# A two-layer hybrid encoder trunk on 8 cores: which products take split weights, and layer 1's cross-attention values taken after the mixing of memory

**Profile.** How to read it: one execution, slowest core, us unless ns; L and a number is a source line. 1 busy time by engine, 2 the same in 40 slices (tenths; PEclk the granted TensorE clock), 3 DMA queues, 4 the chain that set the end, 5 groups by cost and what they waited for, 6 DMA issues and landing times.

```text
span 497.8 us, 7682 instructions; the slowest of 8 cores (490.4 to 497.8 us)
## 1 busy us (share of the span) xinstructions
PE 457.8 (92%) x2651; PEld 345.8 (69%) x2651; DVE 278.1 (56%) x396; ACT 231.5 (47%) x318; POOL 28.9 (6%) x26
## 2 busy tenths in 40 slices
PE   0988989997999899999999999998999999999994
PEld 0867867787997678886888888644559646566662
DVE  2643999999997887588999978104110010110001
ACT  3559797473345686569878855104101110211100
POOL 0000002217201000000000000100000000000000
PEclk9998999997999999999999999999999997999998
DMA  7999992849629999899799999999999996999991
GB/s 207 277 325 344 325 294 86 218 115 303 233 86 286 306 305 282 232 319 290 219 300 332 336 277 350 336 334 344 338 336 342 334 330 229 286 332 338 329 337 62
DMA packets 21828, 140.04 MB, mean 281 GB/s; under 512 B 2464, under 2 KB 3360, under 8 KB 6048
## 3 DMA queue, kind: packets, MB, share of 16 engines
q1 hardware_dynamic: 21792, 139.57, 87.8%
HBM read 139.30 MB, written 0.26 MB: 280 GB/s over the span
## 4 chain that ended last, share of the span: by engine, by line
PE 70%; DVE 11%; issue 8%; ACT 5%; DMA 4%; SPq 1%; DVEq 0%; POOL 0%; ACTq 0%; POOLq 0%
PE gemm_ps L611 18%; PE gemm_ps L592 10%; PE gemm_ps L594 9%; PE gemm_ps L593 9%; PE gemm_ps L614 7%; DMA w_raw<-in_stream 4%; DVE w_lo L426 4%; PE aux_ps L547 3%; PE gemm_ps L629 3%; ACT w_hi L420 2%; PE aux_ps L898 1%; DVE arena L1539 1%; PE aux_ps L748 1%; PE aux_ps L927 1%; PE gemm_ps L588 1%
## 5 line engine op out<-in xcount | busy, mean ns | idle before, releaser
L426 DVE TENSOR_TENSOR w_lo<-w_raw,w_hi 128x2048 fp32r<-128x2048 f32 (+1 forms) x44 | 95.0, 2172 | 15.9 <-ACT w_hi L420 14.9
L420 ACT ACTIVATE w_hi<-w_raw 128x2048 fp32r<-128x2048 f32 (+1 forms) x44 | 79.1, 1816 | 5.1 <-PE gemm_ps L594 4.6
L592 PE MATMUL gemm_ps<-w_hi,xt_hi 128*128 128x512 f32 x112 | 46.6, 416 | 17.7 <-DVE w_lo L426 14.0
L592 PE MATMUL gemm_ps<-w_hi,a_hi 128*128 128x512 f32 x136 | 54.9, 404 | 2.9 <-DVE a_lo L1640 1.9
L426 DVE TENSOR_TENSOR w_lo<-w_extra,w_hi 128x2048 fp32r<-128x2048 f32 (+1 forms) x24 | 53.7, 2242 | 7.0 <-ACT w_hi L420 7.0
L594 PE MATMUL gemm_ps<-w_hi,a_lo 128*128 128x512 f32 x136 | 53.2, 391 | 0.0
L593 PE MATMUL gemm_ps<-w_lo,a_hi 128*128 128x512 f32 x136 | 53.1, 390 | 0.0
L420 ACT ACTIVATE w_hi<-w_extra 128x2048 fp32r<-128x2048 f32 (+1 forms) x24 | 45.1, 1878 | 3.2 <-PE gemm_ps L594 3.1
L593 PE MATMUL gemm_ps<-w_lo,xt_hi 128*128 128x512 f32 x112 | 44.7, 399 | 0.0
L594 PE MATMUL gemm_ps<-w_hi,xt_lo 128*128 128x512 f32 x112 | 44.6, 399 | 0.0
L592 PEld LDWEIGHTS gemm_ps<-w_hi,xt_hi 128*128 128x128 f32 x112 | 21.8, 195 | 23.6 <-issue 19.3
(11 more groups left out here) (221 smaller groups left out, 732.6 us busy)
## 6 DMA issues: line engine op xcount, KB each, us to landing
w_raw<-in_stream SPq DMA_DIRECT2D x62, 1024.0 KB, 11.7
w_extra<-in_stream SPq DMA_DIRECT2D x34, 1024.0 KB, 10.4
w_pairs<-in_stream SPq DMA_DIRECT2D x24, 1024.0 KB, 24.8
w_raw<-in_stream SPq DMA_DIRECT2D x6, 512.0 KB, 11.3
xt_raw<-in_x_feat SPq DMA_DIRECT2D x4, 512.0 KB, 9.8
arena<-in_x_tok SPq DMA_DIRECT2D x2, 1024.0 KB, 20.1
mem_tok<-in_mem SPq DMA_DIRECT2D x1, 1024.0 KB, 15.0
w_extra<-in_stream SPq DMA_DIRECT2D x2, 512.0 KB, 19.7
```

Source lines behind the costliest of these rows:

```text
L420: nc.scalar.activation(w_hi[:, pair, 0:kt], home(u)[:, 0:kt], ACT.Copy).then_inc(w_hi_ready, 1)
L426: nc.vector.tensor_tensor(w_lo[:, pair, 0:kt], home(u)[:, 0:kt], w_hi[:, pair, 0:kt].bitcast(F32), ALU.subtract).then_inc(w_lo_ready, 1)
L592: nc.tensor.matmul(o, hi(k), w_hi[:, slot, n], start=first, stop=False)
```

**Timings so far.**

| what | us |
|---|---|
| median of 3 runs | 498.79 (496.25 to 499.0) |
| the profiled execution's own time | 499.46 |
| its span, first to last instruction, slowest core (5) | 497.8 |
| spans of the other cores | 490.4 to 497.7 |
| HBM read by the slowest core | 139.30 MB |

**Task.**

```python
for l in range(DEPTH):                                   # DEPTH = 2
    h = rmsnorm(x, norm_mix[l])
    if l % 2 == 0:
        z = h @ even_w_in[e]
        q, fz, iv, g, ga, gg = jnp.split(z, EVEN_SPLITS, axis=-1)
        o_a = hgrn2_mixer(q, fz, iv, g, lb_all[e], hgrn_out_norm[e])     # gated linear recurrence
        o_b = conformer_conv(ga, gg, conv_w[e], conv_b[e], ...)          # 31 taps, LayerNorm, silu
        mix = jnp.concatenate([o_a, o_b], axis=-1) @ even_w_out[e]
    else:
        mix = swa_sink_attention(h, swa_w_qkv[o], ...)                   # windows of 128 keys, ALiBi
    x = x + mix
    x = x + memory_cross_attention(rmsnorm(x, norm_xattn[l]), memn, xattn_w_q[l], xattn_w_kv[l], xattn_w_o[l])
    x = x + swiglu_ffn(rmsnorm(x, norm_ffn[l]), ffn_w_in[l], ffn_w_out[l])
return rmsnorm(x, norm_final)

def memory_cross_attention(h, memn, w_q, w_kv, w_o):
    k, v = jnp.split(memn @ w_kv, 2, axis=-1)            # 4 heads of 256
    s = jnp.einsum('bthd,bmhd->bhtm', q, k) * (X_HD ** -0.5)
    o = jnp.einsum('bhtm,bmhd->bthd', softmax(s), v)
    return o @ w_o
```

**Modification.** In words:
- fz comes in five pieces of 1, 1, 2, 2, 2 row tiles instead of four of 2 (`PIECE_ENDS`).
- q, g, EO0 and EO1 (eight units) are no longer split: PE multiplies them by `direct`. For q and g the left side is `x_own`, the core's own 128 tokens times the norm's gain, a 128x1024 product that POOL makes; the memory's transfer waits for it. The mix is copied once by ACT to `a_full`; DVE's difference goes. `SPLIT_UNITS` counts the 61 units that are left, and ring and slots go by it.
- The statistics of x's tokens are taken in two halves; the row for the lower bound lands after them.
- Levels move one K product later on PE, and DVE's taps are divided otherwise around them.
- Layer 1's V10 and V11 come after K1 in the stream. Instead of multiplying the 256 memory rows by them, the kernel transposes the memory (`memory_turn`, `m_tok`), mixes memory rows by the probabilities (`mixed_memory`), and multiplies the mixed rows, 64 tokens for each of 4 heads, by V1 (`direct` with `by_half`).
- `through_keys` writes 64 x 512 outputs (queries as the stationary side) into `y_z`, and `carried_turn` transposes them.
- Bias and gain rows land once, as 8 x 512, and a product with a 0/1 mask spreads them (`spread_row`). ALiBi is made by POOL of slopes and distances. `late_masks` (448 KB) and `late_rows` (16 KB) stand for 1664 KB.
- FFN hidden rows of layer 0 lie tile by tile, high and low parts side by side (`h_parts`).

The core of the diff:

```diff
-PIECES = 4
+PIECE_ENDS = (1, 2, 4, 6, 8)
+PIECES = len(PIECE_ENDS)
...
-    for u in range(2):
-        for i in range(2):
-            run("V10", i, (u,))
...
-    for u in range(2):
-        for i in range(2):
-            run("V11", i, (u,))
+    run("V10")
+    run("V11")
...
+WHOLE = ("q", "g", "EO0", "EO1")
+SPLIT_UNITS = [u for u in range(FIRST_DIRECT) if SOURCES[u][0] not in WHOLE]
...
+        h_parts = nc.alloc_sbuf_tensor_at("h_parts", [P, HT, 2, P], F32R, offset=arena_at)
+        h_hi, h_lo = h_parts[:, :, 0], h_parts[:, :, 1]
...
             sp.wait_ge(s("xt_lo_ready"), KT)
+            sp.wait_ge(s("own_ready"), 1)
             sp.dma_start(mem_tok[:, :, :, :], a["mem"]).then_inc(s("mem_landed"), 16)
...
-            sp.dma_start(s_alibi, a["alibi"]).then_inc(s("alibi_landed"), 16)
-            sp.dma_start(lev_mask[:, 0:2, :], a["folds"]).then_inc(s("folds_landed"), 16)
+            units("V01", "QKVq0")
+            split_free(sp, LAST_IN_ROWS)
+            sp.dma_start(rows_in, a["late_rows"]).then_inc(s("rows_landed"), 16)
...
-                for c in range(4):
+                for d in range(2):
                     for b in range(2):
-                        for d in range(2):
-                            t = (2 * half + d) * P + b * CHUNK
-                            mm = nc.tensor.matmul(bank[:, c * P + b * CHUNK:c * P + b * CHUNK + CHUNK],
-                                                  w[:, 2 * b + d, c * P:c * P + P], y_qt[:, t:t + CHUNK],
-                                                  start=d == 0, stop=d == 1)
+                        t = (2 * half + d) * P + b * CHUNK
+                        mm = nc.tensor.matmul(bank[CHUNK * b:CHUNK * b + CHUNK, :], y_qt[:, t:t + CHUNK],
+                                              w[:, 2 * b + d], start=d == 0, stop=d == 1)
...
-            gemm("q", 0, x_group(OWN))
+            pe.wait_ge(s("own_ready"), 1)
+            direct("q", 0, own_tokens, fold=False)
...
-            gemm("g", 0, x_group(OWN))
+            direct("g", 0, own_tokens, fold=False)
...
-            gemm("EO0", 0, own, halves("mix_ready"), units=(0,))
+            direct("EO0", 0, both, halves("mix_ready"), units=(0,), fold=False)
...
+                def mixed_memory(half, part):
+
+
                     pe.wait_ge(s("xp_turned"), 2 + half + 1)
+                    bank = aux_ps[2 + part if half == 0 else part]
                     for c in range(4):
-                        k, b = 4 * half + c, c // 2
+                        k = 4 * part + c
                         for m in range(MT):
-                            at = (2 * half + m) * P + b * CHUNK
-                            mm = nc.tensor.matmul(aux_ps[2 + half][:, c * CHUNK:(c + 1) * CHUNK],
-                                                  mem_v[1][:, m, k * P:k * P + P], y_pt[:, at:at + CHUNK],
+                            mm = nc.tensor.matmul(bank[:, c * P:(c + 1) * P], m_tok[:, m, k * P:k * P + P],
+                                                  y_pt[:, half * 256 + m * P:half * 256 + m * P + P],
                                                   start=m == 0, stop=m == MT - 1)
+                    mm.then_inc(s("memory_ps"), 1)
...
+                for half in range(2):
+                    pe.wait_ge(s("memory_taken"), 8 + 2 * half + 2)
+                    direct(f"V1{half}", 0, mixed_rows(half), by_half=True)
...
+                nc.tensor.matmul(aux_ps[ROW_BANK[n]][:, :], lev_mask[0:ROW_PARTS, 2 + n], rows_in, start=True,
+                                 stop=True).then_inc(s("rows_ps"), 1)
...
+                spread_row(0)
+                spread_row(1)
                 norm_turn(3, 1)
...
+                row_taken(2)
+                memory_turned(3)
...
             level_product(0)
-            conv_taps(15, 20)
+            conv_taps(15, 17)
+            level_product(1)
+            conv_taps(17, 19)
...
+            pool.wait_ge(s("xt_lo_ready"), KT)
+            tt(x_own, xt_raw[:, :, OWN * P:SEQ], tile_columns(V_MIX, KT, P), ALU.mult).then_inc(s("own_ready"), 1)
```

More of the change, by code:

```diff
@@ L94, in plan_chunks @@
     c("V00 V01", "aa")
-    c("V10 V11", "vv")
+    c("V10 V11", "v")
     c("EO0 EO1 XO00 XO01 QKVq0 QKVq1 QKVk SO0 SO1 XQ10 XQ11 XO10 XO11", "v")
@@ L509, in _ @@
                 if half == 0:
-                    row(lb_rows[:, 0], a["lb"], "lb_landed")
-                unit(CHUNKS["ga"].units[half])
+                    units("ga", "gg")
+            row(lb_rows[:, 0], a["lb"], "lb_landed")
             sp.dma_start(ident[:, :], a["ident"]).then_inc(s("ident_landed"), 16)
@@ L802, in _ @@
             gemm("V00", 1, mem_group(1), units=(1,))
-            gemm("EO0", 0, own, halves("mix_ready"), units=(0,))
+            direct("EO0", 0, both, halves("mix_ready"), units=(0,), fold=False)
             mix_turn(1, "conv_mix_ready", conv_mix)
-            gemm("EO0", 0, own, halves("mix_ready"), units=(1,))
+            direct("EO0", 0, both, halves("mix_ready"), units=(1,), fold=False)
             def norm_turn(n, half):
@@ L1010, in window_attention @@
                 mm.then_inc(s("sk_ps"), 1)
-                pe.wait_ge(s("m_whole"), 1)
-                direct("V10", 0, mem_rows(0), units=(0,), fold=False)
+                pe.wait_ge(s("memory_taken"), 3)
                 pe.wait_ge(s("sk_turned"), 1)
@@ L1021, in window_attention @@
                         mm.then_inc(s("ss_ps"), 1)
-                direct("V10", 1, mem_rows(1), units=(0,), fold=False)
+                spread_row(2)
+                memory_turn(3)
+                pe.wait_ge(s("rows_taken"), 3)
+                pe.wait_ge(s("memory_taken"), 4)
                 for j in range(PAIRS):
@@ L1028, in window_attention @@
                         mm.then_inc(s("sp_ps"), 1)
-                        if j < PAIRS - 1:
-                            direct("V10", 0, mem_rows(0), units=(1,), fold=False)
                 pe.wait_ge(s("sp_turned"), 2)
@@ L1039, in window_attention @@
                 mm.then_inc(s("so_ps"), 1)
-                direct("V10", 1, mem_rows(1), units=(1,), fold=False)
                 direct("SO0", 0, own_rows, halves("swa_ready"))
@@ L1045, in window_attention @@
                 fold_turn(4, 1)
-            gemm("EO1", 0, own, units=(0,))
+            direct("EO1", 0, both, units=(0,), fold=False)
             norm_turn(1, 0)
-            gemm("EO1", 0, own, units=(1,))
+            direct("EO1", 0, both, units=(1,), fold=False)
             cross_attention_0()
```

409 lines of the change are left out of this document (239 added, 170 removed).

**After the run.** Change in run time: -1.6%.

The changed kernel takes 490.08 us (median of 4 runs) where the kernel before, beside it, takes 498.25: 8.2 less, a ratio of 0.9835, 95% interval 0.980 to 0.987. The forecast was 487.0 with a range of 480 to 496, from 499.46 for the profiled execution. The changed kernel's profiled execution took 488.81, with a span of 487.3 on its slowest core (6); against 499.46 and 497.8 that is 10.65 and 10.5 less, of 12.5 forecast. The kernel before's profiled execution is the slowest of its runs and the changed kernel's the fastest, each 1.2 to 1.3 from its median; that is the whole difference between 8.2 and 10.65.

A forecast was written before the change was run, and what follows sets the result against it. PE's chain was taken to set the end, with transfers ending 2 us before it. Front -3.8, spread_row +0.8, window attention -3.9 and cross-attention 1 -5.6 sum to -12.5: from 499.46 to 487.0 us, range 480 to 496.

The forecast's parts named there:

- V10 is used at 374.7-6.9+17.4+9.8+1.8 = 396.8: Layer 1's last 25 units wait for V10's slot; last landing 77.5 later, at 474.3, PE's end at 477.7.
- Transfers bind the end: Rival at the kernel's end: 23 units take 3.46 each after V10, giving 493.1 us; chance 0.11.
- The front, -3.8: Layer 0 up to the mixing projection -4.4, direct EO0 and EO1 +0.6; the FFN passes the gain on.
- The stop at level(1): Layer 0's levels: PE's 3.08 stop and 3.0 lost to the lower clock behind it both go, -6.1.
- EO direct +0.6: Layer 0, EO0 and EO1 unsplit: four units cost +2.7, mostly offset by less waiting for splits; net +0.6.
- spread_row, +0.8: Two products before norm_turn(3,1) cost 1.7, about half filling PE's wait for the residual: +0.8 (0 to 1.7).
- Window attention, -3.9: Layer 1, first query product to SO0: SO0 7.1 sooner, 3.2 charged for lower clock; net -3.9, bounds -7 and -1.
- Cross-attention 1, -5.6: Layer 1's cross-attention: 42.2 becomes 36.6, with key steps of 1.8 and lower clock counted as 0.
- the rival of 493.6: Key steps in cross-attention 1 don't overlap, 3.44 each instead of 1.8: +6.6 in all; chance 0.08.
- x_own locked out: Slower rival in layer 0: GpSimd's product misses VectorE's idle stretch, q starts near 76, not 61: +15, 502; chance 0.06.
- the gain is eaten: Rival: front 0 (+3.8) and clock down from the attention through the mixing (+6): 496.8, no change; chance 0.09.
- Cheaper than charged: Rival: no clock loss (-3.2) and no wait for the taps (-1.3): 482.5; chance 0.10.

The follow-up runs named there:

- two_slots: Changed kernel with two more slots for weight units in layer 1, behind the window attention's probabilities and ALiBi: 0.9768 of the kernel before.
- qg_split: Changed kernel with q and g split again, the new order of levels and taps kept: 0.9832 of the kernel before.
- levels_only: Kernel before with only the new order of levels and taps: 1.0014 of the kernel before.
- order_undone: Changed kernel with the old order of levels and taps, q and g still direct: 47.5 us from g's last use to V00's; no total time given.
- fill: Changed kernel with useless matrix products in PE's idle stretches of the window attention: 0.9807 of the kernel before.
- keys_serial: Changed kernel with through_keys' two loops exchanged, so products of one 64-row half follow each other: 0.9802 of the kernel before.
- pieces4: Changed kernel with fz in four pieces of two row tiles again, as before: 494.2 us in one execution.
- fill_slots: Changed kernel with both the useless products of fill and the two extra slots of two_slots: 491.3 us twice, 0.9828 of the kernel before.

**Why the prediction was right, and where not.**

**Sum.** Forecast 12.5, measured 10.5 by the span and 8.2 by the medians. Up to the last FFN the sum held in total, 12.8 on the slowest core at FI1_0's start (427.7 to 414.9) and 13.5 in the median core, but by terms that miss and make each other up: there 10.6 of the forecast 12.5 had come at XO10's start (416.8 to 406.2), and 2.1 more came inside XO10, which the forecast had at 0. What failed is the step "V10 is used at 374.7-6.9+17.4+9.8+1.8 = 396.8", and with it "They nearly touch, with PE last". V10's slot came free at 400.0: key steps began at 370.7, not 367.8: 0.9 of that stood already at the first query product (314.8 in the chain, for a forecast 313.9), and 2.0 came behind SO0's start, where the low clock ran on. The 77.5 us from there to the last landing were right (400.0 to 477.7), and the last landing came 3.4 later than the 474.3 forecast, at the time of PE's forecast end, 477.7. So PE ended at 479.4, with 2.0 us more in FFN 1 (64.6 for 62.5). On PE's side the later start of the key steps was made up behind V10, where no charge had been taken off for XO10's low clock (7.47 before, 5.33 now); for the transfers that came too late. The rival "Transfers bind the end" was right in kind; its 3.46 for a unit was not, and the 303 GB/s of the earlier trace rows were the wait for slots. two_slots takes the 2 us away. Two of the signs that the forecast named for being wrong came: PE waiting for landings in the last 60 us, and a low clock through SO0. Its "transfers idle near 380 to 397" did not: they ran at a share of 0.96 to 1.00 to 398.

Of the Trainium skill's figure, about 358 GB/s for a core when both of a pair stream (HBM Reference, Specifications), the rows again show less: 339 to 344 at a share of 0.99 to 1.00. By that figure the tail would be some 3.5 us shorter, an estimate.

**The front, -3.8.** Measured -3.2 at FO01's end in the median core. The total was near by parts that were wrong. q's end: -1.0 in the median core (69.3 to 68.3), as forecast, but not for the splits: the finer pieces give 2.3, which I had put at nothing, and q's direct product costs 1.2, which I had put inside waits. g's costs 1.9 (39.0 from q's end to g's in qg_split, 40.9 here), for 1.4. The stop at level(1): I gave its 6.1 to the new order; levels_only and order_undone show that the order gives nothing and that q and g taken out of the ring and out of VectorE's queue give all of it, 3.6 from g's end to V00's with the late taps in it, where 4.8 was forecast. Taps: 1.3 forecast, 1.63. So at V00's end 2.7 was won, for 4.4.

The term that was too large there is the 3.0 for the lower clock. Cores 0 and 7 of the kernel before have the same stop, and their clock stays up behind it; the next level follows by 3.85, not 6.8. But then PE waits again, for VectorE, ahead of the fourth level (timeline of PE, core 0, before):

```profile
117.42 1.13 PE L748 MATMUL aux_ps<-scratch 128*128 128x128 f32 x8 [3.13 <-DVE scratch L1570]
130.89 1.13 PE L748 MATMUL aux_ps<-scratch 128*128 128x128 f32 x8 [1.93 <-DVE scratch L1570]
```

From g's end to V00's these two take 51.0 us, the slowest core 51.6: the low clock was worth 0.6 there, not 3.0, because VectorE was the later engine.

EO direct +0.6: EO1 less V00 was 15.0 before and is 15.7, and from EO1's end to the scores of the cross-attention it is 0.5 less (16.1 to 15.6), so +0.2. From the scores to FO01's end it is another 0.7 less (124.1 to 123.4), which was forecast as 0 and which no run explains.

**spread_row, +0.8.** The distance from FO01's end to QKVq0's start grew by 1.0 on the slowest core. Right.

**Window attention, -3.9.** Measured -3.8 to SO0's start (40.0 to 36.2) on the slowest core. The charge of 3.2 for the clock was the term that was mis-sized: fill, with the clock up, takes 32.5 to there, so the low clock costs 3.7 of the 36.2, and SO0 itself lost 1.9 more (7.30 for 5.40 in fill); in the median core it costs 4.7 up to FI1_0. Without the clock the latency part gained 7.5 for the forecast 7.1.

**Cross-attention 1, -5.6.** Measured -6.6 (42.2 to 35.5), with key steps of 1.8 and pairs of mixes at 3.8. The clock stayed up here. XO10 behind it gained 2.1 more (7.47 to 5.33), where "before it cost the mixing stretch about as much, so 0" had set the clock's cost before against one to come that did not come. The price of a key step, on which the rival of 493.6 stood, was right, its reason (pairs side by side) not: keys_serial.

**x_own locked out**, the slower rival: did not come. The product ran at 38.9 to 40.8, inside VectorE's gap, as placed. Rival "the gain is eaten": its cause, a low clock from the attention on, came true for 20 us on the slowest core; its size not. Of "Cheaper than charged" neither part came: the clock fell, and the taps were waited for.

Still open: no run takes back the change of the values V1 alone, nor the fewer bytes alone, so the two largest terms rest on distances between instructions, on what stands between them, and on the step prices. The 0.7 between the scores and FO01, the size of pieces4's loss at the end and the place of fill_slots are open too.

**What to carry to other kernels.**

A gain on one engine lasts until the next resource's last landing: when two are within a few us at the end, sum both to the end, with the wait for a slot as an event, not a rate. A stop is set by all that stands in the queue of the engine that feeds it; here moving it a step on gave nothing, and taking work out of that queue did. A low clock costs its time only where PE is the later engine. And where the start or the clock varies by core, read it over all cores: the slowest alone led to the 3.0 for the clock and hid what the pieces gave.

**What the runs showed of the hardware.**

A float32 product with 64 output rows costs half of one with 128 (0.43 against 0.86 for 512 columns), wherever its neighbours write: its two instructions start 0.006 to 0.013 us apart. I had put this down to two halves side by side.

The same stop does not bring the clock down on every core. With the one of 3.0 to 3.1 before a level it fell on six of eight cores in before, on six of eight in levels_only and on five of six in qg_split; behind the one of 1.7 in order_undone on none of cores 0 to 5. In the window attention of the changed kernel it fell at the scores, behind stops of 1.0 and 0.7, on four cores (on the slowest from 334.3 to 354.8), and only in the long stop behind them on the other four; ten products of no use kept it up on all eight. The Trainium skill (TensorE: Matmul & The Clock Gate, Part 1) has the clock at 1.2 GHz for an idle array and 2.4 for a busy one; the trace agrees, with 0.51 and 1.00 in the two windows.
